# Second block's gates and ups: the weights' high half times both halves of the rows in one 512-column product, the two sides of a bank added on VectorE

**Profiler page.** How to read it: one execution, slowest core, us unless ns; L and a number is a source line. 1 busy time by engine, 2 the same in 40 slices (tenths; PEclk the granted TensorE clock), 3 DMA queues, 4 the chain that set the end, 5 groups by cost and what they waited for, 6 DMA issues and landing times.

```text
span 1757.6 us, 25993 instructions
## 1 busy us (share of the span) xinstructions
PE 1692.2 (96%) x10796; PEld 1458.5 (83%) x10796; DVE 1167.7 (66%) x1300; ACT 941.7 (54%) x1067; POOL 238.9 (14%) x209
## 2 busy tenths in 40 slices
PE   6999998999999998999979999999999999999999
PEld 3887886888689896788867889889998889979998
DVE  2647667899965867899986576564547756655453
ACT  4435445877544555688755463453436645445342
POOL 0420020000025002001005402000001710210000
PEclk9999998999999999999999999999999999999999
DMA  9975586999855246799937345456645634536551
GB/s 361 361 258 192 205 315 243 366 366 380 309 165 194 97 140 224 282 375 377 338 112 274 121 126 187 167 176 208 216 168 186 210 121 144 182 130 218 190 192 72
DMA packets 190915, 393.18 MB, mean 224 GB/s; under 512 B 6128, under 2 KB 110576, under 8 KB 174928
## 3 DMA queue, kind: packets, MB, share of 16 engines
q1 hardware_dynamic: 188384, 381.71, 61.9%
q0 software_dynamic: 1712, 7.50, 1.2%
q10 hardware_dynamic: 704, 2.33, 0.4%
HBM read 390.46 MB, written 1.05 MB: 223 GB/s over the span
## 4 chain that ended last, share of the span: by engine, by line
PE 76%; DVE 8%; POOL 6%; ACT 5%; issue 5%; DMA 1%; POOLq 0%; SPq 0%; DVEq 0%; ACTq 0%
PE ps L584 22%; PE ps L586 21%; PE ps L585 21%; DVE low L2010 3%; PE ps L697 2%; ACT whi L1398 2%; POOL TB L2938 1%; PE ps L905 1%; PE ps L873 1%; PE ps L716 1%; PE ps L888 1%; DMA AR<-in_w_ada 1%; PE ps L602 1%; POOL small L2801 1%; DVE Hl L2064 1%
## 5 line engine op out<-in xcount | busy, mean ns | idle before, releaser
L2010 DVE TENSOR_TENSOR low<-raw,whi 128x2048 fp32r<-128x2048 f32 x310 | 711.7, 2304 | 351.5 <-ACT whi L1398 349.4
L1398 ACT ACTIVATE whi<-raw 128x2048 fp32r<-128x2048 f32 x310 | 591.1, 1914 | 326.8 <-PE ps L586 284.1
L584 PE MATMUL ps<-Hh,whi 128*128 128x256 f32 x1536 | 438.7, 286 | 0.0
L586 PE MATMUL ps<-Hh,low 128*128 128x256 f32 x1536 | 434.5, 283 | 0.0
L585 PE MATMUL ps<-Hl,whi 128*128 128x256 f32 x1536 | 434.5, 283 | 0.0
L584 PEld LDWEIGHTS ps<-Hh,whi 128*128 128x128 f32 x1536 | 294.4, 192 | 14.2 <-issue 13.6
L585 PEld LDWEIGHTS ps<-Hl,whi 128*128 128x128 f32 x1536 | 294.5, 192 | 0.6
L586 PEld LDWEIGHTS ps<-Hh,low 128*128 128x128 f32 x1536 | 294.4, 192 | 0.0
L584 PE MATMUL ps<-whi,Hh 128*128 128x512 f32 (+1 forms) x640 | 246.2, 385 | 18.4 <-DVE low L2010 7.5
L586 PE MATMUL ps<-whi,Hl 128*128 128x512 f32 (+1 forms) x640 | 241.5, 377 | 0.0
L585 PE MATMUL ps<-low,Hh 128*128 128x512 f32 (+1 forms) x640 | 241.4, 377 | 0.0
(11 more groups left out here) (341 smaller groups left out, 2168.5 us busy)
## 6 DMA issues: line engine op xcount, KB each, us to landing
raw<-in_w_gu SPq DMA_DIRECT2D x80, 1024.0 KB, 5.3
raw<-in_w_ff SPq DMA_DIRECT2D x66, 1024.0 KB, 5.1
raw<-in_w_in SPq DMA_DIRECT2D x58, 1024.0 KB, 5.4
raw<-in_w_d SPq DMA_DIRECT2D x40, 1024.0 KB, 5.5
raw<-in_w_gate SPq DMA_DIRECT2D x32, 1024.0 KB, 5.4
ada<-in_w_ada SPq DMA_DIRECT2D x16, 1024.0 KB, 6.7
raw<-in_w_out SPq DMA_DIRECT2D x16, 1024.0 KB, 5.1
AR<-in_w_ada SPq DMA_DIRECT2D x13, 1024.0 KB, 8.8
```

What stands on the lines that cost most here:

```text
L584: pe.matmul(out, lhs[0], rhs[0], start=start, stop=False)
L586: return pe.matmul(out, lhs[1], rhs[0], start=False, stop=stop)
L1398: act.activation(wide(i, whi), wide(i, raw), ACT.Copy).then_inc(*up("w_hi", i))
L2010: dve.tensor_tensor(wide(i, low), wide(i, raw), wide(i, whi).bitcast(F32), ALU.subtract).then_inc(*up("w_lo", i))
```

**Timings so far.**

| what | value |
|---|---|
| median of 3 runs | 1761.6 us (1757.0 to 1761.62) |
| the profiled execution's own time | 1759.37 us |
| its span in the profile | 1757.6 us |
| mean granted TensorE clock | 0.983 |
| TensorE busy | 1692.2 us (96%) |
| VectorE busy | 1167.7 us (66%) |
| ScalarE busy | 941.7 us (54%) |
| DMA | 393.18 MB, mean 224 GB/s |

**Reference program.**

```python
SEQ, D_MODEL, DEPTH = 256, 1024, 2
FF_HIDDEN = -(-8 * D_MODEL // (3 * 256)) * 256      # 2816 = 11 * 256

def hybrid_layer(x, ...):                           # second block, one layer
    ...
    a, g = jnp.split(rms_norm(x, norm_ffn_g) @ w_ffn_in, 2, axis=-1)
    return x + (jax.nn.silu(a) * g) @ w_ffn_out
```

**Patch.** The two halves of the rows become neighbours in one tensor `HH` (partition, k, half, row), so that both can stream past one block of weights. In gates and ups of tiles 2 to 10, `by_cols_split` gives each half j of a unit its own bank: the weights' high half is multiplied by both halves of the rows in one product of 512 columns, and the weights' low half by the rows' high half in one product of 256 columns, added to the right side of the bank. VectorE then adds the left and right side of each bank with a reduction over two elements, the gate's sum into the slot of the activations, the up's into `T1`. SiLU and the product with the up work on these sums, and the order in the queues of ScalarE and VectorE is changed accordingly.

```diff
-        H = sb("Hh", [P, 8, S], F32R), sb("Hl", [P, 8, S], F32R)
+        HH = sb("HH", [P, 8, 2, S], F32R)
+        H = HH[:, :, 0, :], HH[:, :, 1, :]
...
+            def by_cols_split(u, key, freed):
+                pe.wait_ge(*lo_made(u[0]))
+                for j in range(2):
+                    b = bank(pe, *key, j)
+                    for k in range(8):
+                        hi, lo = u[1][:, k, j * P:(j + 1) * P], u[2][:, k, j * P:(j + 1) * P]
+                        both = HH[:, k, :, :].rearrange("p h s -> p (h s)")
+                        if k < 7:
+                            pe.matmul(b[:, :], hi, both, start=k == 0, stop=False)
+                            pe.matmul(b[:, S:2 * S], lo, H[0][:, k, :], start=False, stop=False)
+                        else:
+                            pe.matmul(b[:, S:2 * S], lo, H[0][:, k, :], start=False, stop=False)
+                            ins = pe.matmul(b[:, :], hi, both, start=False, stop=True)
+                    ins.then_inc(*up("mm", *key, j))
+                    leave((*key, j), (freed, *key, j))
+                spent[u[0]] = (*key, 1)
...
                 for i in range(2, n):                               # TensorE
-                    u = unit(kind, l, "g", i)
-                    b = bank(pe, "g", kind, l, i)
-                    by_cols(u, ("g", kind, l, i), b, H)
+                    by_cols_split(unit(kind, l, "g", i), ("g", kind, l, i), "added")
                     if i == 2:
                         acts_turned(0)
-                    u, key = unit(kind, l, "u", i), ("u", kind, l, i)
-                    b = bank(pe, *key)
-                    by_cols(u, key, b, H)
-                    leave(("g", kind, l, i), ("silu", kind, l, i))
-                    leave(key, ("gated", kind, l, i))
+                    by_cols_split(unit(kind, l, "u", i), ("u", kind, l, i), "added")
...
                 def silu(i):                                        # ScalarE
-                    act.wait_ge(*at("mm", "g", kind, l, i))
-                    if i >= 2:
-                        act.wait_ge(*at("act_lo", kind, l, i - 2))
-                    act.activation(act_slot(i), ps("g", kind, l, i)[:, :].rearrange("p (f t) -> p f t", f=2), ACT.Silu
-                                   ).then_inc(*up("silu", kind, l, i))
+                    act.wait_ge(*at("added", "g", kind, l, i, 1))
+                    act.activation(act_slot(i), act_slot(i), ACT.Silu).then_inc(*up("silu", kind, l, i))
...
                 for i in range(2, n):
+                    silu(i)
                     taken(kind, l, "g", i)
                     if i == 2:
                         act_hi(0)
                     taken(kind, l, "u", i)
-                    silu(i)
...
+                ups = T1[:, 1024:1536].rearrange("p (f t) -> p f t", f=2)      # VectorE
+                def added(what, i, out):
+                    if what == "g":
+                        dve.wait_ge(*(at("mm", "aT", kind, l, i - 2) if i < 4 else at("act_lo", kind, l, i - 2)))
+                    for j in range(2):
+                        dve.wait_ge(*at("mm", what, kind, l, i, j))
+                        dve.tensor_reduce(out[:, j, :], ps(what, kind, l, i, j)[:, :].rearrange("p (h s) -> p s h", h=2), AX.X, ALU.add
+                                          ).then_inc(*up("added", what, kind, l, i, j))
...
                 def gated(i):
+                    s = act_slot(i)
                     dve.wait_ge(*at("silu", kind, l, i))
-                    dve.wait_ge(*at("mm", "u", kind, l, i))
-                    s = act_slot(i)
-                    dve.tensor_tensor(s, s, ps("u", kind, l, i)[:, :].rearrange("p (f t) -> p f t", f=2), ALU.mult
-                                      ).then_inc(*up("gated", kind, l, i))
+                    dve.wait_ge(*at("added", "u", kind, l, i, 1))
+                    dve.tensor_tensor(s, s, ups, ALU.mult).then_inc(*up("gated", kind, l, i))
...
                 for i in range(2, n):
+                    added("g", i, act_slot(i))
                     taken(kind, l, "g", i)
                     if i == 2:
                         act_lo(0)
+                    added("u", i, ups)
+                    gated(i)
                     taken(kind, l, "u", i)
-                    gated(i)
```

**Forecast.** TensorE was taken to bound the second block's two feed-forward stages. A saving of 7.2 us in its products, with 0 to 2 us allowed for exposed waits, gave a forecast of 1755.0 us, range 1748.0 to 1761.0.

**Effect.** About level: a run takes 0.16% less time than it did.

With the change the kernel takes 1757.43 us (median of 20 runs, 1755.97 to 1759.67); before it took 1760.72 us (20 runs, 1756.73 to 1765.14). The ratio is 0.9984, with a 95% interval of 0.9978 to 0.999: faster by 0.16%, about 2.8 us (the medians differ by 3.3 us, the means by 2.8). The profiled execution took 1757.08 us, with a span of 1755.3 us and a mean granted clock of 0.984.

A forecast was written before the change was run, and what follows sets the result against it.

The forecast's parts named there:

- TensorE bounds the stage, so fewer products save time: Second block's two feed-forward stages: TensorE busy throughout two 40 us stretches, VectorE half, ScalarE 40%; product spacing counts.
- The saving per block, 0.0125 us or 7.2 us in all: Gates and ups: 0.360 us per block of weights becomes 0.3475; 576 blocks save 7.2 us, all on the path.
- Exposed waits of 0 to 2 us: Allowance of 0 to 2 us for exposed waits in the second block's feed-forward stages.
- The argument that a delay of 2 us stays hidden: ScalarE's SiLU now precedes a weight split, but splits are made four units ahead, hiding about 2 us.
- VectorE has room: Four additions more per turn, 0.68 us each, bring 2.7 us; TensorE needs about 17 us per turn.
- The way to slower: In-order queues expose 0.68 + 0.58 us in each of 18 turns: 22.7 us added, 1777 us; chance of slower 0.08.
- the bare count: Gates and ups of both layers: 576 blocks at 0.0125 us each, 7.2 us saved.

**Why the prediction was right in the range and too large in its gain.**

The main cause of the measured outcome: TensorE sets the time of the second block's feed-forward, and one product of 512 with one of 256 takes 352.6 ns per block of weights where three of 256 took 360 ns. Over 576 blocks that is 4.3 us; about 2 us of it are lost again in two waits, one at the start of each layer's feed-forward, and the second block became 2.5 us shorter: 1757.43 us against 1760.72 us, a ratio of 0.9984 (0.9978 to 0.999). In what follows a down is the product with `w_ffn_out`, and a turn is one gate, one up and one down.

- **TensorE bounds the stage, so fewer products save time: right.** It is busy for 40.0 us of 40 before and after, and with three products per block put back into the changed kernel, alone, the time went to 1763.0 us, beside 1761.29 us of the kernel before on the same chip, and the second block lasted 4.4 us longer than with the change. The gain is in the products.
- **The saving per block, 0.0125 us or 7.2 us in all: mis-sized, 4.3 us measured.** The price of 0.2275 us for a product of 512 was read where all products have 512 columns, that of 0.120 us where all have 256, and the two were added. In the changed kernel they alternate: nearly every product of 512 then takes 224 to 241 ns, 235 in the mean, and one of 256 takes 117 ns in the mean. With the same products grouped by width, alone, the products of one bank (eight of either width) fell from 2.82 us to 2.77 or 2.79, those of all banks from 203.1 to 201.0 us, and the kernel measured 1756.14 us. So 2.1 of the missing 2.9 us are the alternation; the other 0.8 us are still missing in the grouped order, which changes width less often but does change it.
- **Exposed waits of 0 to 2 us: about right in size, by luck, as the place was not seen.** The argument that a delay of 2 us stays hidden looked at the weights, split four units ahead. At the start of a layer's feed-forward the first down also needs tile 0's activations, split in the same two queues, with no turn to spare. TensorE is listed as idle there for 0.79 us in each layer, and the down starts 1.04 us later than without the wait: 2.1 us in both layers, the upper end of what was allowed. With ScalarE's first SiLU put behind that split again, alone, the wait vanished, and the second block became 1.9 us shorter (1756.31 us).
- **VectorE has room: right.** An addition takes 0.684 us where 0.68 was set, and its busy time rose by 44.9 us (1167.7 to 1212.6) without TensorE waiting in later turns.
- **The way to slower, an addition and a SiLU exposed in each turn (1777 us): did not happen.** A new wait of TensorE came in the first turn of each layer alone, 2.1 us in all against the 22.7 us of this way.
- **The number.** 1755.0 us was forecast and 1757.43 us measured, inside 1748.0 to 1761.0. That says little, as the range held the kernel before as well (1760.72 us). From the 1761.6 us known then, 6.6 us were to be gained, and the runs gained about 2.8, or 0.16%: within the 0.3% that had the lesser chance of 0.34, where more than 0.3% faster had 0.58. With both remedies together, products grouped and the split first, the kernel took 1753.62 us and the second block lasted 6.5 us less than before, near the 7.2 us of the bare count: the two shortfalls account for most of the difference.

The Trainium skill's page "TensorE: Matmul & The Clock Gate", section "Back-to-back issue gap", puts the isolated distance of products at full clock at N / 2.4 + 2.5 ns; by that, one product less per block would be worth an estimated 576 x 2.5 = 1.4 us. This trace differs: 0.120 and 0.227 us at 256 and 512 columns, each in a stream of its own width, leave 2 x 0.120 - 0.227 = 0.013 us that does not depend on the columns, and the measured saving is 4.3 us.

**What to carry to other kernels.**

A product's price depends on its neighbours: read it in a stream of the same mix, and where widths are mixed in one accumulation, try them grouped by width before alternating them; here that was worth 2.1 us in 203. When an operation is put ahead of others in an in-order queue, check the first turn of the stage by itself: the slack that later turns have, because work runs units ahead, is not there yet. The idle time listed at a wait can be less than what the wait costs; compare the starts with those of the same place without the wait (here 0.79 and 1.04 us). A saving of a few ns per instruction shows in the starts of the timeline where run times overlap.

**What the runs showed of the hardware that was not expected.**

TensorE's distances in the alternating stream follow a fixed pattern that repeats every three blocks, the same in turns of either layer but for the first one or two blocks of a bank: 233 and 117, 241 and 120, 236 and 113 ns for a product of 512 and one of 256, 1060 ns in all or 353.3 per block. In a stream of one width they are 226 to 227 and 120 ns. It is the change of width that is dear: where a down follows an alternating bank, the bank's last product of 512 takes 235 ns, the first of the down 234 and the next 226. Behind a longer run of 256 five are slow, 233, 236, 228, 233 and 231 ns in the median before it is 227. That is so in the grouped order and, with the same five numbers, in the kernel before, where the down follows the gate and up of 256 columns; there the products of 512 neither have both halves of the rows as their source nor go to the bank of the products of 256. No run here shows what in TensorE causes it; that VectorE or ScalarE disturb it is unlikely, since the pattern does not shift with their work.

SBUF in place of a bank as the source did not make the small operations cheaper: SiLU took 632 ns where it had taken 579, VectorE's product 692 where it had taken 681.
